# Hybrid attention and convolution layer with expert retrieval on eight cores: the last V tile ahead of the convolution means, the attention product between them

## The chip, the cores and the metric

The kernel runs on all eight NeuronCores of one Trainium2 chip, cores 0 to 3 on one die and 4 to 7 on the other. Each core computes 64 of the 512 positions and repeats for itself what it needs of the others (keys and values of all positions). The cores exchange nothing. The metric is the device time of one execution in microseconds (us), taken on the slowest core; lower is better.

## What is computed

One decoder layer with D = 1024, S = 512, batch 1, all in float32. Cut to what matters:

```python
xn = rmsnorm(x, ln_mix);  z = xn @ w_in           # q | k | v | forget gate | GLU value | GLU gate
q, k = rmsnorm(q), rmsnorm(k)                     # 8 heads of 64
F = cumsum(log_sigmoid(f_logit + b_f))
logits = q @ k.T * 64**-0.5 + F[t] - F[s]         # causal
y_attn = softmax(logits) @ v
u = a * sigmoid(g)                                # GLU, 512 channels
y_conv = silu(layernorm(causal_depthwise_conv(u, width 31) + conv_b))
h = x + concat(rmsnorm(y_attn), rmsnorm(y_conv)) @ w_out
# experts: 8 heads, product keys, top 16 of 128 x 128, softmax over the 16
h = h + sum_e gate_e * gelu(expert_u[e] . rmsnorm(h)) * expert_v[e]
h = h + sigmoid(rmsnorm(h) @ w_pl_gate) * (p @ w_pl_proj)
```

## The kernel before

Each engine has its own hand-written instruction stream, and every dependence is a counting semaphore (`wait_ge`). The order in which an engine's instructions are written is the order in which it runs them, so an instruction that waits holds up everything behind it on its engine.

**Stages.** A front part computes K, Q, the GLU halves, V, the attention, the convolution branch and the residual sum `h1`. After it come the expert retrieval (query projection, key scores, top-16 selection on VectorE), 128 gathers of 128 rows of 4 KB each by GpSimd (expert rows `u` and `v`, line 453), dot products on VectorE (line 916), weighted sums on TensorE (line 1233), and last the gate and the output.

**K and V in three products.** K and V are projected for all 512 positions. Activations and weights are split in a high and a low part (`xhi`, `xlo`, `whi`, `wlo`); ScalarE makes the high part of a weight tile (`split_hi`), VectorE the low part (`split_lo`), and TensorE sums three products per piece (lines 963 to 965). V comes in four weight tiles, `token_tile(CC)` to `token_tile(CC + 3)`, of 24 matmuls each; four token groups `t` accumulate over all tiles in PSUM banks 4 to 7 (`VBANK`). The last tile signals `v_mm` after each group. ScalarE (t = 0, 2) and VectorE (t = 1, 3) then scale each bank into `vv`.

**Attention.** With logits in banks 0 to 3, VectorE takes the row maximum (`row_max`), ScalarE the exponential with its row sum in `den`, VectorE the reciprocal `rden` and the product `pr * rden` (`probs`, lines 668 to 672). TensorE transposes `pr` (`probs_transpose`), ScalarE copies the result out (`probs_out`), and the product with `vv` goes to bank 4 (line 1128, `att_mm`). VectorE multiplies its diagonal blocks with a gain into `yap` (line 802).

**Convolution branch.** GpSimd forms eight products of window and taps (`prod`, line 435) in two buffers; VectorE reduces each to 32 outputs of `y` (`conv_sums`, line 655), so that product n waits for sum n - 2. Then `y` gets its bias (line 783). The layer norm follows in steps counted by `ln_steps`: channel mean of `y` on TensorE (`mean`, line 969), `yc = y - mean` on VectorE (line 786), square on ScalarE, mean of squares on TensorE, root on ScalarE, reciprocal, products and the add of the shift on VectorE, sigmoid on ScalarE, product, and `ycp`, which the second half of the output projection reads. Each branch's own norm is a scale per token (`token_mean`, a root on ScalarE, `rgrp`), applied when the halves of the projection, `project(0)` and `project(1)` (line 1120), are added into `h1` (lines 817 and 824).

**Transfers.** SyncE issues all weight tiles into a ring of 16 slots (`raw`, line 369) as slots come free. `gate_w` lies over `xhi` and `xlo`, and the buffers of the gathers (`gbuf`) over `xr`, `whi` and `wlo`; so SyncE waits for the end of V (`v_mm`, line 355) before it issues six late tiles into `gbuf` (lines 357 and 359) and the last quarter of `gate_w` (line 335), and then for the first projection before four more ring tiles.

## Time and profile before

| | us |
|---|---|
| median of 3 runs | 369.14 |
| lowest and highest | 365.12, 370.86 |
| profiled execution | 361.17 |
| its span on the slowest core (core 3) | 359.4 |
| spans of the eight cores | 353.9 to 359.4 |

| engine | busy us | share of the span |
|---|---|---|
| TensorE (matmul) | 203.7 | 57% |
| VectorE | 188.7 | 53% |
| ScalarE | 76.3 | 21% |
| GpSimd | 177.7 | 49% |

The span runs from the first to the last instruction of a core; the time of the execution also holds what lies around it. The front part ends, on core 3, where `h1` is formed at 112.32 us, and the gathers begin at 127.86 us. In the profile, PE is TensorE, PEld its weight loads, DVE VectorE, ACT ScalarE, POOL GpSimd, and SPq the queue of SyncE. Times in a timeline are us from the span's start. The granted clock is a share of 2.4 GHz. Several instructions of one kind in a row are merged (x8), and adjacent instructions of one engine can overlap a little.

### The profile page before, as it was taken

To read this page: it belongs to the slowest core of one execution; us is meant where nothing else is said; L and a number is where in the kernel's file an instruction comes from. 1 tells how busy PE (TensorE), PEld (TensorE's weight loads), DVE (VectorE), ACT (ScalarE), POOL (GpSimd) and SP (SyncE) were. 2 spreads that over 40 slices of the span, in tenths; PEclk is the share of its full clock that TensorE was granted. 3 is DMA by queue.
4 is the path that set the end of the run, shared out by engine and by line. 5 is a ranking of instruction groups with operands and counts; after the bars stand their busy time and mean duration, and the time that the engine had idled before them with its cause. 6 is when DMAs were issued, how large, how long until landed. Compare 5 with 4: busy or idle time off the path is not lost.

```text
span 359.4 us, 3020 instructions; the slowest of 8 cores (353.9 to 359.4 us)
## 1 busy us (share of the span) xinstructions
PE 203.7 (57%) x1037; PEld 103.5 (29%) x1037; DVE 188.7 (53%) x397; ACT 76.3 (21%) x120; POOL 177.7 (49%) x172
## 2 busy tenths in 40 slices
PE   2899899992998884303950008760000009765784
PEld 1686447682864741201300002110000002111121
DVE  2557527996233687799508779016789571000011
ACT  4573346331351210405200014100000000000022
POOL 7237005455000066677578886564887667654000
PEclk9999899998899998555995557895555557999999
DMA  7999975996089249999999999999999999999500
GB/s 156 294 330 347 338 252 164 326 357 208 0 264 320 120 136 296 312 329 329 348 310 341 312 318 326 319 337 331 320 327 319 322 332 326 337 321 326 198 5 29
DMA packets 29311, 98.69 MB, mean 275 GB/s; under 512 B 3184, under 2 KB 4080, under 8 KB 29296
## 3 DMA queue, kind: packets, MB, share of 16 engines
q0 software_dynamic: 18432, 67.12, 57.2%
q1 hardware_dynamic: 10864, 31.39, 26.9%
q8 instruction: 8, 0.13, 0.1%
q14 instruction: 7, 0.06, 0.1%
HBM read 98.23 MB, written 0.26 MB: 274 GB/s over the span
## 4 chain that ended last, share of the span: by engine, by line
DMA 36%; PE 22%; POOL 13%; DVE 12%; issue 7%; SPq 6%; ACT 2%; POOLq 0%; DVEq 0%
DMA gbuf<-v_in,idx 20%; POOL gbuf L453 11%; DMA gbuf<-u_in,idx 10%; PE ps L1233 6%; DMA raw<-stream_in 5%; SPq L369 4%; PE ps L1049 2%; PE ps L1247 2%; PE ps L1169 2%; DVE both_p L672 2%; DVE y L655 2%; DVE junk L916 1%; POOL prod L435 1%; DVE wlo L645 1%; PE ps L1128 1%
## 5 line engine op out<-in xcount | busy, mean ns | idle before, releaser
L1233 PE MATMUL ps<-gbuf,dg 128*64 128x512 f32 x256 | 73.4, 684 | 120.2 <-DMA gbuf<-v_in,idx 68.8
L453 POOL DMA_INDIRECT gbuf<-u_in,idx x64 | 69.7, 1088 | 71.7 <-DVE idx L884 41.3
L916 DVE SCALAR_TENSOR_TENSOR junk<-gbuf,xn 128x1024 f32<-128x1024 f32 x64 | 78.5, 1226 | 50.5 <-issue 29.1
L453 POOL DMA_INDIRECT gbuf<-v_in,idx x64 | 69.4, 1084 | 31.7 <-issue 15.4
L1233 PEld LDWEIGHTS ps<-gbuf,dg 128*64 128x64 f32 x256 | 16.3, 150 | 176.7 <-issue 97.2
L435 POOL TENSOR_TENSOR prod<-uT,colc 128x992 f32<-128x992 f32 x8 | 19.9, 2492 | 32.8 <-DVE uT L764 23.5
L963 PE MATMUL ps<-whi,xlo 128*128 128x512 f32 x64 | 27.2, 425 | 9.3 <-DVE wlo L677 6.9
L964 PE MATMUL ps<-wlo,xhi 128*128 128x512 f32 x64 | 26.4, 412 | 0.0
L965 PE MATMUL ps<-whi,xhi 128*128 128x512 f32 x64 | 26.2, 409 | 0.0
L942 DVE TENSOR_TENSOR h<-ps,h 128x256 f32<-128x256 f32 x2 | 0.8, 420 | 47.4 <-PE ps L1233 47.4
L620 ACT ACTIVATE gel<-dot 128x16 f32<-128x16 f32 x4 | 0.9, 216 | 116.7 <-DVE junk L916 80.9
L963 PEld LDWEIGHTS ps<-whi,xlo 128*128 128x128 f32 x64 | 13.0, 203 | 12.7 <-DVE xlo L661 6.8
L965 PEld LDWEIGHTS ps<-whi,xhi 128*128 128x128 f32 x64 | 13.0, 202 | 3.0
L964 PEld LDWEIGHTS ps<-wlo,xhi 128*128 128x128 f32 x64 | 13.0, 204 | 2.7
L645 DVE TENSOR_TENSOR wlo<-raw,whi 128x1024 fp32r<-128x1024 f32 x7 | 10.4, 1483 | 2.3 <-ACT whi L465 2.2
L629 ACT ACTIVATE h2T<-ps 128x256 f32<-128x256 f32 x1 | 0.4, 383 | 50.0 <-PE ps L1151 50.0
L661 DVE SCALAR_TENSOR_TENSOR xlo<-xr,colc,xhi 128x512 fp32r<-128x512 f32 x8 | 5.9, 774 | 9.3 <-ACT xhi L472 9.2
L1169 PE MATMUL ps<-raw,h1g 128*64 128x256 f32 (+1 forms) x64 | 10.8, 489 | 0.0
L655 DVE TENSOR_REDUCE y<-prod 128x32 f32<-128x992 f32 x8 | 9.4, 1178 | 1.8 <-POOL prod L435 1.8
L1049 PE MATMUL ps<-raw,xno 128*64 128x512 f32 x32 | 8.8, 711 | 1.2 <-DMA raw<-stream_in 1.2
L425 POOL TENSOR_TENSOR xacc<-xacc,both_p 128x512 f32<-128x512 f32 x6 | 8.3, 1379 | 0.9
L625 ACT ACTIVATE gate_w<-gate_w,colc 128x1024 f32<-128x1024 f32 x8 | 8.5, 1133 | 0.0
(227 smaller groups left out, 292.0 us busy)
## 6 DMA issues: line engine op xcount, KB each, us to landing
raw<-stream_in SPq DMA_DIRECT2D x39, 512.0 KB, 13.0
gate_w<-gate_in SPq DMA_DIRECT2D x4, 1024.0 KB, 9.5
gbuf<-stream_in SPq DMA_DIRECT2D x6, 512.0 KB, 9.2
xr<-xT_in SPq DMA_DIRECT2D x3, 512.0 KB, 11.1
gbuf<-u_in,idx POOLq DMA_INDIRECT x64
gbuf<-v_in,idx POOLq DMA_INDIRECT x64
xr<-xT_in SPq DMA_DIRECT2D x2, 256.0 KB, 3.6
raw<-stream_in SPq DMA_DIRECT2D x2, 256.0 KB, 4.8
```

The lines of the kernel that those rows point to most:

```text
L369: sp.dma_start(raw[:, s % RING], stream[src]).then_inc(w_in[s % RING], 16)
L435: pool.tensor_tensor(prod[:, n % 2], window, taps, ALU.mult).then_inc(prod_done, 1)
L453: pool.indirect_dma_start(gbuf[:, m % GBUF], None, expert_u if rows == "u" else expert_v, bass.IndirectOffsetOnAxis(ap=idx[:, j, i:i + 1], ...
L645: dve.tensor_tensor(wlo[:, i % SPLIT], raw[:, s % RING], whi[:, i % SPLIT], ALU.subtract).then_inc(wlo_done, 1)
L655: dve.tensor_reduce(y[:, c, half * OWN // 2:(half + 1) * OWN // 2], prod[:, n % 2], AX.X, ALU.add).then_inc(conv_done, 1)
L916: dve.scalar_tensor_tensor(junk[:], gbuf[:, m % GBUF], 1.0, xn2[:], ALU.mult, ALU.mult, accum_out=dot[:, j, i:i + 1]).then_inc(dot_done, 1)
L963: pe.matmul(dst, w_lo, a_hi, start=first, stop=False)
L964: pe.matmul(dst, w_hi, a_lo, start=False, stop=False)
L965: return pe.matmul(dst, w_hi, a_hi, start=False, stop=last)
L1049: last = pe.matmul(ps[h * OWN:(h + 1) * OWN, 7].rearrange("p (m n) -> p m n", m=CC), xno[:, k, HALO:], raw[:, slot:slot + CC, k * P:(k + 1 ...
L1169: last = pe.matmul(ps[i * OWN:(i + 1) * OWN, bank, 0:n * P].rearrange("p (r n) -> p r n", r=n), h1g[:, half, c], part, start=(c == 0 and h ...
L1233: last = pe.matmul(ps[h * OWN:(h + 1) * OWN, 5], dg[:, j % 2, i], gbuf[:, m % GBUF, h * S:(h + 1) * S], start=(j == 0 and i == 0), stop=end)
```

## The change

On TensorE, `token_tile(CC + 3)` moves ahead of the mean of `y`, and the mean of squares moves behind the attention product. The token mean of the convolution branch goes to bank 7 in place of bank 3 and no longer waits for `ya_sd`. In the first V tile, two waits (`negf_done`, `qb_done`) move to the second and third token group. On ScalarE, `probs` scales the probabilities, one round behind the exponentials, and VectorE keeps the reciprocal alone (`probs_scale`). ScalarE's copies of `vv` move ahead of the first square, and VectorE's copies of `vv` ahead of `yc`, and `yap` ahead of the reciprocal of the layer norm. The whole diff:

```diff
@@ -537,11 +537,18 @@
             act.activation(bias[OWN:], negf, ACT.Copy).then_inc(neg_hi, 1)
             split_hi(V0 + 2)
 
+            def probs(j):
+                act.wait_ge(rden_done, j + 1)
+                act.activation(pr[:, j], pr[:, j], ACT.Copy, scale=rden[:, j:j + 1]).then_inc(pr_done, 1)
+
             for j in range(CC):
                 act.wait_ge(max_done, j + 1)
                 act.activation(pr[:, j], ps[:, j], ACT.Exp, bias=nmax[:, j:j + 1],
                                accum_out=den[:, j:j + 1]).then_inc(exp_done, 1)
+                if j:
+                    probs(j - 1)
             split_hi(V0 + 3)
+            probs(CC - 1)
 
             def probs_out(j):
                 act.wait_ge(pT_mm, j + 1)
@@ -552,11 +559,11 @@
             probs_out(1)
             probs_out(2)
             probs_out(3)
-            act.wait_ge(ln_steps, 2)
-            act.activation(ysq[:], yc[:], ACT.Square).then_inc(ysq_done, 1)
             for t in (0, 2):
                 act.wait_ge(v_mm, t + 1)
                 act.activation(vv[:, t], ps[:, VBANK[t]], ACT.Copy, scale=rb[:, t, 0:1]).then_inc(v_done, 1)
+            act.wait_ge(ln_steps, 2)
+            act.activation(ysq[:], yc[:], ACT.Square).then_inc(ysq_done, 1)
             act.wait_ge(ln_mm, 2)
             root(rstd[:], ps[:, 3, OWN:2 * OWN], ln=True).then_inc(ln_sd, 1)
             act.wait_ge(ya_out, 2)
@@ -571,7 +578,7 @@
             act.wait_ge(ya_mm, 1)
             root(rgrp[:, 0:1], ps[:, 3, 3 * OWN:3 * OWN + 1]).then_inc(ya_sd, 1)
             act.wait_ge(ln_mm, 3)
-            root(rgrp[:, 1:2], ps[:, 3, 2 * OWN:2 * OWN + 1]).then_inc(conv_sd, 1)
+            root(rgrp[:, 1:2], ps[:, 7, 0:1]).then_inc(conv_sd, 1)
             act.wait_ge(h1_done, 2)
             act.activation(wk[:], h1[:], ACT.Square, accum_out=sq[:, 0:1]).then_inc(h1sq_done, 1)
             act.wait_ge(h1_mm, 1)
@@ -665,11 +672,9 @@
                 dve.wait_ge(logits, j + 1)
                 dve.tensor_reduce(nmax[:, j:j + 1], ps[:, j], AX.X, ALU.max, negate=True).then_inc(max_done, 1)
 
-            def probs(j):
+            def probs_scale(j):
                 dve.wait_ge(exp_done, j + 1)
                 dve.reciprocal(rden[:, j:j + 1], den[:, j:j + 1]).then_inc(rden_done, 1)
-                dve.wait_ge(rden_done, j + 1)
-                dve.tensor_scalar(pr[:, j], pr[:, j], rden[:, j:j + 1], None, ALU.mult).then_inc(pr_done, 1)
 
             dve.wait_ge(cols_in, 16)
             x_lo(0)
@@ -775,31 +780,29 @@
             for j in range(CC):
                 if j + 1 < CC:
                     row_max(j + 1)
-                probs(j)
+                probs_scale(j)
                 conv_sums(1)
             split_lo(V0 + 3)
             conv_sums(3)
             dve.wait_ge(conv_done, 2 * CC)
             dve.tensor_tensor(y[:], y[:], gains(C_CB, CC, OWN), ALU.add).then_inc(ln_steps, 1)
+            for t in (1, 3):
+                dve.wait_ge(v_mm, t + 1)
+                dve.tensor_scalar(vv[:, t], ps[:, VBANK[t]], rb[:, t, 0:1], None, ALU.mult).then_inc(v_done, 1)
             dve.wait_ge(ln_mm, 1)
             dve.wait_ge(ln_steps, 1)
             dve.tensor_tensor(yc[:], y[:], all_chunks(ps[:, 3, 0:OWN], CC), ALU.subtract).then_inc(ln_steps, 1)
-
-
-            for t in (1, 3):
-                dve.wait_ge(v_mm, t + 1)
-                dve.tensor_scalar(vv[:, t], ps[:, VBANK[t]], rb[:, t, 0:1], None, ALU.mult).then_inc(v_done, 1)
+            dve.wait_ge(att_mm, 1)
+            for i in range(2):
+                rows = slice(i * DH, (i + 1) * DH)
+                gain = colc[rows, C_YA:C_YA + CC].unsqueeze(2).broadcast_to([DH, CC, OWN])
+                dve.tensor_tensor(yap[rows], diagonal(i), gain, ALU.mult).then_inc(ya_out, 1)
             dve.wait_ge(ln_sd, 1)
             dve.reciprocal(rstd[:], rstd[:]).then_inc(ln_steps, 1)
             dve.wait_ge(ln_steps, 3)
             dve.tensor_tensor(yc[:], yc[:], all_chunks(rstd[:], CC), ALU.mult).then_inc(ln_steps, 1)
             dve.wait_ge(ln_steps, 4)
             dve.tensor_tensor(yc[:], yc[:], gains(C_LG, CC, OWN), ALU.mult).then_inc(ln_steps, 1)
-            dve.wait_ge(att_mm, 1)
-            for i in range(2):
-                rows = slice(i * DH, (i + 1) * DH)
-                gain = colc[rows, C_YA:C_YA + CC].unsqueeze(2).broadcast_to([DH, CC, OWN])
-                dve.tensor_tensor(yap[rows], diagonal(i), gain, ALU.mult).then_inc(ya_out, 1)
             dve.wait_ge(ln_steps, 5)
             dve.tensor_tensor(yc[:], yc[:], gains(C_LB, CC, OWN), ALU.add).then_inc(ln_steps, 1)
             dve.wait_ge(csg_done, 1)
@@ -983,8 +986,10 @@
                 for t in range(TT):
                     if n == CC and t == 0:
                         pe.wait_ge(u_done, 2)
+                    if n == CC and t == 1:
+                        pe.wait_ge(negf_done, 1)
+                    if n == CC and t == 2:
                         pe.wait_ge(qb_done, 2)
-                        pe.wait_ge(negf_done, 1)
                     tok = slice(t * P, (t + 1) * P)
                     for c in range(2):
                         k, part = 2 * i + c, slice(c * DA, (c + 1) * DA)
@@ -1102,11 +1107,9 @@
             token_tile(CC + 2, VBANK, v_mm)
             probs_transpose(2)
             probs_transpose(3)
+            token_tile(CC + 3, VBANK, v_mm)
             pe.wait_ge(ln_steps, 1)
             mean(ps[:, 3, 0:OWN], ones_a, y, CC).then_inc(ln_mm, 1)
-            token_tile(CC + 3, VBANK, v_mm)
-            pe.wait_ge(ysq_done, 1)
-            mean(ps[:, 3, OWN:2 * OWN], ones_a, ysq, CC).then_inc(ln_mm, 1)
 
             def project(group, bank, src):
 
@@ -1128,6 +1131,8 @@
                     last = pe.matmul(ps[:, 4, j * P:(j + 1) * P], vv[:, t, j * P:(j + 1) * P], pT[:, j, t],
                                      start=(t == 0), stop=(t == TT - 1))
             last.then_inc(att_mm, 1)
+            pe.wait_ge(ysq_done, 1)
+            mean(ps[:, 3, OWN:2 * OWN], ones_a, ysq, CC).then_inc(ln_mm, 1)
             for c in range(CC):
                 for h in range(2):
                     last = pe.matmul(ps[h * OWN:(h + 1) * OWN, 2, c * P:(c + 1) * P], xo[:, h * CC + c, HALO:], ident[:],
@@ -1139,8 +1144,7 @@
             pe.wait_ge(ln_sd, 1)
             token_mean(ps[:, 3, 3 * OWN:3 * OWN + 2], yasq).then_inc(ya_mm, 1)
             pe.wait_ge(ysq_done, 2)
-            pe.wait_ge(ya_sd, 1)
-            token_mean(ps[:, 3, 2 * OWN:2 * OWN + 2], ysq).then_inc(ln_mm, 1)
+            token_mean(ps[:, 7, 0:2], ysq).then_inc(ln_mm, 1)
             pe.wait_ge(yc_done, 1)
             project(1, 1, ycp)
 
```

## Rows read from the trace of the kernel before

**Rows 1.** The page's section 4, the chain of work that ended last, by line.

```profile
DMA gbuf<-v_in,idx 20%; POOL gbuf L453 11%; DMA gbuf<-u_in,idx 10%; PE ps L1233 6%; DMA raw<-stream_in 5%; SPq L369 4%; PE ps L1049 2%; PE ps L1247 2%; PE ps L1169 2%; DVE both_p L672 2%; DVE y L655 2%; DVE junk L916 1%; POOL prod L435 1%; DVE wlo L645 1%; PE ps L1128 1%
```

**Rows 2.** Timeline of TensorE, core 3: start us, duration us, instruction [idle before <- what ended it].

```profile
74.51 1.03 PE L1086 MATMUL ps<-ident,both_p 128*128 128x128 f32 x8
75.30 0.47 PE L963 MATMUL ps<-whi,xlo 128*128 128x512 f32 x1
...
80.87 1.03 PE L1086 MATMUL ps<-ident,both_p 128*128 128x128 f32 x8
88.27 1.97 PE L969 MATMUL ps<-y,ones_a 128*128 128x64 f32 x8 [6.36 <-DVE y L783]
89.99 0.77 PE L963 MATMUL ps<-whi,xlo 128*128 128x512 f32 x1
...
97.12 1.00 PE L969 MATMUL ps<-ysq,ones_a 128*128 128x64 f32 x8
98.13 3.84 PE L1128 MATMUL ps<-both_p,xr 128*128 128x128 f32 x32
...
106.42 0.65 PE L975 MATMUL ps<-ones_a,qn 128*64 128x2 f32 x16
108.07 0.63 PE L975 MATMUL ps<-ones_a,ysq 128*64 128x2 f32 x16 [0.99 <-ACT rgrp L469]
```

**Rows 3.** Windows of core 3: length, busy us of each engine, TensorE clock, transfer share, GB/s.

```profile
88.30:93.40 5.10, 5.10 (x16) 4.42 (x17) 0.42 (x1) 0.88 (x2) 0.00 (x0) 0.50 0.00 1
200.00:345.00 145.00, 56.15 (x192) 11.74 (x192) 63.02 (x129) 7.86 (x11) 86.66 (x79) 0.72 0.94 309
```

**Rows 4.** Timeline of VectorE, core 3.

```profile
70.95 1.92 DVE L672 TENSOR_SCALAR both_p<-both_p,rden 128x512 f32<-128x512 f32 x1
72.80 1.17 DVE L655 TENSOR_REDUCE y<-prod 128x32 f32<-128x992 f32 x1
...
81.27 1.21 DVE L645 TENSOR_TENSOR wlo<-raw,whi 128x1024 fp32r<-128x1024 f32 x1
...
97.32 0.75 DVE L791 TENSOR_SCALAR xr<-ps,rms 128x512 f32<-128x512 f32 x1 [1.98 <-PE ps L965]
...
99.55 0.42 DVE L797 TENSOR_TENSOR yc<-yc,colc 128x256 f32<-128x256 f32 x1
102.01 0.88 DVE L802 TENSOR_TENSOR yn<-ps,colc 64x256 f32<-64x256 f32 x2 [2.03 <-PE ps L1128]
...
112.32 0.88 DVE L824 SCALAR_TENSOR_TENSOR h<-ps,rgrp,xacc 128x256 f32<-128x256 f32 x2 [3.13 <-PE ps L1120]
```

**Rows 5.** Timeline of GpSimd, core 3, a convolution product.

```profile
70.39 2.19 POOL L435 TENSOR_TENSOR prod<-uT,colc 128x992 f32<-128x992 f32 x1 [1.53 <-DVE y L655]
```

**Rows 6.** Timeline of ScalarE, core 3.

```profile
102.92 0.78 ACT L564 ACTIVATE qn<-ps 64x256 f32<-64x256 f32 x2 [4.44 <-DVE yn L802]
103.71 1.28 ACT L566 ACT_TABLE_LOAD   x1
105.01 0.42 ACT L566 ACTIVATE qsq<-yc 128x256 f32<-128x256 f32 x1
...
113.23 0.63 ACT L576 ACTIVATE xacc<-h 128x512 f32<-128x512 f32 x1 [4.24 <-DVE h L824]
```

**Rows 7.** Issues of line 357, the late query tiles, core 3.

```profile
L357 SPq DMA_DIRECT2D gbuf<-stream_in x4: 328/430/1542, 97.3 to 98.6; - x4
...
DMA to landing us min/median/max: 5.4/7.6/9.8
```

**Rows 8.** Spans and mean granted TensorE clock of two of the eight cores.

```profile
core 2: 353.9 us, clock 0.815
core 3: 359.4 us, clock 0.815
```

**Rows 9.** Timeline of GpSimd, first expert gather, core 2 and then core 3.

```profile
124.38 1.18 POOL L453 DMA_INDIRECT gbuf<-u_in,idx  x1 [41.42 <-DVE idx L884]
...
127.86 1.18 POOL L453 DMA_INDIRECT gbuf<-u_in,idx  x1 [41.33 <-DVE idx L884]
```

## The prediction, made before the changed kernel was run

> **What bounds the kernel now.** I read the page's chain of work that ended last first. The largest items are the transfers of the expert rows v and u of the last stage, 20% and 10% of the span, with GpSimd's issues of them, 11% [rows 1]. The change touches nothing there, so the question splits in two: how much earlier is the front part done, and does an earlier front part pull the end with it?
>
> For the front part I read the TensorE timeline of the slowest core, core 3, and looked for places where it waits. In the stretch from the third V tile to the residual sum there are two waits [rows 2]. The transposes of the last probabilities start at 80.87 us; by the spacing of the earlier pair (74.51 to 75.30, 0.8 us) they free the engine at about 81.7. Then it stands still, 6.36 us by the row, until VectorE's `y` is ready at 88.27. Only then does it run the channel mean of `y` (88.27 to 89.99) and the last V tile (89.99 to 97.12), the mean of squares and the attention product (from 98.13). The second wait is 0.99 us ahead of the token mean of `ysq` at 108.07, and ends with ScalarE's root. The windows show what the first wait does beyond its length: from 88.3 to 93.4 us TensorE's granted clock is 0.50, the 1.2 GHz level [rows 3]. The operands of the last V tile are there long before: its low part is made by VectorE at 81.27, taking 1.21 us [rows 4], so done at 82.5, while the matmuls wait until 89.99 behind the mean. So the path is VectorE's and GpSimd's convolution until 88.27 and TensorE's own work after that, up to `h1` at 112.32 [rows 4].
>
> **TensorE's new order, and the sum.** Only the places of existing instructions change; no matmul is added. Working forward from 81.7:
> The last V tile follows the transposes at once. Its price at full clock is that of the third V tile, from 75.30 to 80.87, 5.57 us [rows 2], against 7.13 us before. It ends at 87.2.
> The mean of `y` then costs what the warm mean of squares costs, 97.12 to 98.13, 1.01 us, against 1.72 us cold [rows 2]. It ends at 88.2. It needs `y`, which I take to be ready before 87.2 (below).
> The attention product needs all four V tiles scaled. The last scaling is a VectorE instruction of 0.75 us [rows 4] that starts when the V tile ends, so it is done at about 88.2, under the mean of `y`. From the attention product's start to the end of what follows (transposes of x, first half of the output projection) the row takes 98.13 to 106.42, 8.29 us; one mean of squares of 1.01 us now lies inside it. So 88.2 + 8.3 + 1.0 = 97.5.
> The first token mean takes 0.65 us; from the start of the second one, 108.07, over the second half of the projection to `h1` at 112.32 are 4.25 us [rows 2, 4]. The wait on the root (0.99 us) is gone, because the second mean now goes to another bank. So 97.5 + 0.65 + 4.25 = 102.4, against 112.32.
> The gain on the path is 9.9 us: 6.6 of waiting in front of `y` (6.36 by the row, and 0.2 to 0.3 by which the tile can follow its transposes sooner), 7.13 − 5.57 = 1.6 for the tile's clock, 1.72 − 1.01 = 0.7 for the mean's, and 1.0 for the root.
>
> **VectorE and GpSimd.** The product of GpSimd takes 2.19 us, starting at 70.39, and VectorE's scaling of the probabilities that starts at 70.95 lasts 1.92 us, to 72.87, just past the product's end at 72.58 [rows 4, 5]. I read it so that the two exclude each other and VectorE waits inside its instruction. Taking the scaling from VectorE removes three such stretches from its queue, so that GpSimd's next product is no longer held up by late sums. The last five products then run nearly back to back from about 69.9: 5 × 2.19 = 11.0, plus 1.2 for one collision with the last low part, plus the last sum of 1.17 [rows 4] and the add of the bias, about 0.4: `y` at 83.7. The unknown is how much of the order survives. Upper bound: nothing is gained and `y` comes at 88.2 as now, 1.0 us after the V tile's end, which costs 1.0 of the 9.9. The low part of the last tile is at worst where it is now, 82.5, which costs 0.8 instead (the tile is then late, and `y` is hidden again). With `y` at 83.7 the low part is ready near 78 and both cost nothing. The lower bound of this edit is the better end, nothing: TensorE is busy until 87.2 either way. I take nothing. The gain is therefore TensorE's order; the ScalarE edit only buys its slack, 3.5 us.
>
> **ScalarE.** It gets four scalings of 128x512. Before has no such instruction in this form. Nearest is the square of `h1`, the same size and also from SBUF, 0.63 us, which I take; the bounds are 0.42, the sigmoid of half the columns, and twice that, 0.84 [rows 6]. Each stands between two exponentials whose row maxima come some 2 us apart or more, and the first is due at TensorE only when the second V tile ends, about 74.5, the last two at 80.87. Behind them in ScalarE's queue stand the last tile's high part and the copies `probs_out`. All four together are 2.5 us; done near 75.5, they are 5 us ahead of their reader, so nothing. If that cover went, it would be at most four times 0.84, 3.4.
>
> **The layer norm behind attention.** This is the one place where work moves onto a thin cover. The mean of squares ends at 93.0. From it hang root, reciprocal and two products (in the trace 98.13 to 99.97, 1.84 us [rows 2, 4]), the add of C_LB (0.42), sigmoid (0.42 [rows 6]), two more products and the square; `yap` (0.88 [rows 4]) is now ahead of them but ready at 92.9, so it delays nothing. On ScalarE the two squares of attention (0.78) and the table load for the sigmoid, 1.28 us [rows 6], stand behind the root (an estimate of 0.35: what the 1.84 us leave beside the VectorE steps). VectorE is at the sigmoid's input by 95.3; ScalarE by 93.4 + 0.8 + 1.3 = 95.5, and ScalarE decides: sigmoid done at 96.0, `ycp` and the second square at 96.9. TensorE asks for the square at about 98.1, after the first projection. The slack is 1.2 us. Bounds: nothing as taken; and the chain of 3.9 us at one and a half times, 1.95, so 0.7 us of loss.
>
> The row has the sigmoid's load begin at 103.71 and last 1.28 us, with the activation right behind it at 105.01 [rows 6]. The Trainium skill (ScalarE: Activation LUTs, What ACT_TABLE_LOAD costs) adds a drain of about 1.38 us to each switch, 2.66 us in all. By the row the sum stays; by the rule `ycp` would come at 98.3 and the sum would lose 0.2 us.
>
> **Queues.** SyncE waits for the last V tile before it issues the query and projection tiles, the last quarter of `gate_w`, and, after the first projection, four more tiles. That wait ends with the tile, 9.9 us earlier. In the window after 88.30 the transfer share is 0.00 [rows 3], so everything issued before has landed by then and the tiles at 87.2 meet a nearly empty queue. In the trace the four query tiles are issued at 97.3 to 98.6 and land at most 9.8 us later [rows 7], by 108.4, with their reader behind `h1`, whose last half is written until 113.2 [rows 4]; both sides move alike and at least 4.8 us of slack stay. GpSimd's queue is only its products and then the gathers, which wait for indices. At the start of the first V tile two waits move one and two tiles back; TensorE may start a little sooner, but the logits behind it wait for VectorE's `neg_lo`, so nothing (and no loss, as both waits are met by then).
>
> **Does the end follow?** The first gather is issued at 127.86 on core 3, whose span is 359.4, and at 124.38 on core 2, whose span is 353.9 [rows 8, 9]. From first gather to end: 231.5 and 229.5 us. The core that starts 3.5 us earlier ends 5.5 us earlier, although both read the same memory. The transfer share from 200 to 345 us is 0.94 at 309 GB/s [rows 3]: a stage at its own rate, moved as a whole. I take one to one, with 2 us either way from the two cores' difference.
>
> The profiled execution took 361.17 us around a span of 359.4; less 9.9, 351.3. The runs shown have a median of 369.14, 8 us above it (365.12 to 370.86), so I put the same 9.9 under the median: 359.2.
>
> **The rivals.** (Two per cent, about what a measurement of this kernel can tell from no change, is 7.4 us.)
> *Likeliest, 0.74: the front part is 9 to 10 us shorter and the end follows.* 359.2; its own range is 354 to 363.
> *The end doesn't follow, 0.12.* The gathers of eight cores share memory; if the chip's rate, not a core's start, sets the end, the gain is partly waited for again. For it: share 0.94. Against it: the two cores above. Half the gain lost gives 364.2.
> *The layer norm becomes the wait, 0.06.* With its squares behind the attention product, each of its steps is late at once. It takes over once the chain is 1.2 us longer than the 3.9; at twice its length the loss is 2.7, time 361.9.
> *The change doesn't do what it says, 0.03.* The low part or `y` stays as late as now; the loss is 1 us and the clock stays up: 360.2. It would be seen, but not in the time.
> *Slower, 0.05: the gather stage lengthens.* Eight cores whose front parts are bound by TensorE alone arrive with more equal phases and the gather rate falls. The stage is 217 us (127.86 to 345); 4.6% more eats the gain, and from 8% on (17.3 us) the kernel is over 2% slower; at 8.5% it is 377.7. Against it: cores already start within 3.5 us of one another.
>
> Faster by over 2% needs a gain of 7.4: the likeliest case gives that but for some 0.06 of it, and the third and fourth add some 0.04: 0.72. Within 2%: 0.24. Slower: 0.04. The range runs from 353.0 (gain 11.9 with the end 2 us ahead, and the runs' own spread of some 4 us below the median) to 366.0 (half the gain lost, plus that spread upward).
>
> **What would show it.** Right: no TensorE wait between the transposes and the attention product and a granted clock of 1.00 there; `y` ready before the V tile ends; `h1` near 102.4; the first gather near 118 on the slowest core; the same 230 us from there to the end. Wrong: a wait ahead of the second half of the projection that ends with VectorE or ScalarE (layer norm), scalings on ScalarE well above 0.7 us, a late `y`, or first gathers 10 us earlier with ends that aren't.

## The result, and the profile after

| | before | after |
|---|---|---|
| median time, us | 367.13 (4 runs, 364.53 to 370.86) | 356.20 (4 runs, 348.96 to 362.03) |
| profiled execution, us | 361.17 | 350.45 |
| its span on the slowest core, us | 359.4 (core 3) | 348.6 (core 5) |
| spans of the eight cores, us | 353.9 to 359.4 | 341.6 to 348.6 |

The ratio of after to before is 0.963, with a 95% interval of 0.957 to 0.968. The kernel is faster, by 10.9 us between the medians (their own ratio is 0.970) and 10.8 between the two spans. In some executions two or more cores of the chip run at a lower granted clock; the ratios leave out the slowest of these executions, the medians do not, and the distances and spans compared below are those of cores that keep their clock.

The page of the changed kernel, its span, section 1 (busy us, share, instructions) and section 4 (the chain that ended last, by engine and by line), answers to [rows 1]:

```profile
span 348.6 us, 3018 instructions; the slowest of 8 cores (341.6 to 348.6 us)
...
PE 202.2 (58%) x1037; PEld 101.4 (29%) x1037; DVE 182.7 (52%) x393; ACT 78.8 (23%) x124; POOL 181.7 (52%) x172
...
DMA 33%; PE 31%; another core or an unknown queue 11%; POOL 9%; SPq 5%; issue 4%; DVE 3%; ACT 2%; POOLq 0%; DVEq 0%; ACTq 0%
DMA gbuf<-v_in,idx 20%; POOL gbuf L453 9%; PE ps L1237 8%; DMA gbuf<-u_in,idx 8%; DMA raw<-stream_in 6%; SPq L369 4%; PE ps L966 2%; PE ps L968 2%; PE ps L1173 2%; PE ps L967 2%; PE ps L1251 2%; PE ps L1054 2%; PE ps L1123 2%; PE ps L1131 1%
```

The expert rows `v` are again the largest item, 20% of a shorter span, and the rows `u` have 8%. No convolution or layer norm line of VectorE or GpSimd is left in the list of lines, and TensorE's own lines (L966 to L968, the three products) have entered it. Three of the eight cores answer to [rows 8]:

```profile
core 2: 343.2 us, clock 0.830
core 3: 345.9 us, clock 0.834
...
core 5: 348.6 us, clock 0.813
```

The TensorE timeline of the slowest core, core 5, over the stretch of [rows 2] (start us, duration us, instruction):

```profile
78.00 1.03 PE L1091 MATMUL ps<-ident,both_p 128*128 128x128 f32 x8
78.79 0.48 PE L966 MATMUL ps<-whi,xlo 128*128 128x512 f32 x1
...
84.34 1.00 PE L972 MATMUL ps<-y,ones_a 128*128 128x64 f32 x8
85.35 3.84 PE L1131 MATMUL ps<-both_p,xr 128*128 128x128 f32 x32
89.03 1.00 PE L972 MATMUL ps<-ysq,ones_a 128*128 128x64 f32 x8
...
90.89 3.60 PE L1123 MATMUL ps<-raw,yn 128*64 128x512 f32 x16
94.32 0.58 PE L978 MATMUL ps<-ones_a,qn 128*64 128x2 f32 x16
94.75 0.61 PE L978 MATMUL ps<-ones_a,ysq 128*64 128x2 f32 x16
95.22 1.06 PE L1123 MATMUL ps<-raw,yn 128*64 128x512 f32 x4
```

No row has an idle time in brackets, nor has any of the rows left out up to the second half of the projection: the waits of 6.36 and 0.99 us of [rows 2] are gone. The second pair of transposes starts at 78.00, the mean of `y` at 84.34, the attention product at 85.35, the second token mean at 94.75. The windows (columns as in [rows 3]) show the clock:

```profile
78.00:88.00 10.00, 10.00 (x64) 8.89 (x63) 3.54 (x5) 4.17 (x6) 0.64 (x1) 1.00 0.67 232
...
200.00:340.00 140.00, 64.53 (x217) 13.84 (x219) 57.88 (x123) 10.14 (x15) 84.51 (x76) 0.74 0.89 300
```

Over the last V tile it is 1.00, the 2.4 GHz level, where [rows 3] had 0.50. VectorE on the same core, answering to [rows 4]:

```profile
72.42 2.07 DVE L652 TENSOR_TENSOR wlo<-raw,whi 128x1024 fp32r<-128x1024 f32 x1
...
79.90 0.42 DVE L788 TENSOR_TENSOR y<-y,colc 128x256 f32<-128x256 f32 x1
...
84.55 0.75 DVE L791 TENSOR_SCALAR xr<-ps,rms 128x512 f32<-128x512 f32 x1 [1.98 <-PE ps L968]
...
89.23 0.88 DVE L799 TENSOR_TENSOR yn<-ps,colc 64x256 f32<-64x256 f32 x2 [3.42 <-PE ps L1131]
...
99.00 0.88 DVE L827 SCALAR_TENSOR_TENSOR h<-ps,rgrp,xacc 128x256 f32<-128x256 f32 x2 [2.65 <-PE ps L1123]
```

`y` is ready at 80.3, 4.0 us before its mean is taken. The low part of the last tile is made at 72.42 and takes 2.07 us in place of 1.21; GpSimd's products run beside it. `h1` starts at 99.00. ScalarE, answering to [rows 6], with one of the four scalings (L542), the second square and the root:

```profile
68.12 0.71 ACT L542 ACTIVATE both_p<-both_p,rden 128x512 f32<-128x512 f32 x1
...
93.31 0.41 ACT L577 ACTIVATE ysq<-yc 128x256 f32<-128x256 f32 x1
93.74 1.28 ACT L469 ACT_TABLE_LOAD   x1
95.03 0.64 ACT L469 ACTIVATE rgrp<-ps,epsc 128x1 f32<-128x1 f32 x2
```

and GpSimd, answering to [rows 5] and [rows 9], with five products in a row and the first gather:

```profile
66.95 11.69 POOL L435 TENSOR_TENSOR prod<-uT,colc 128x992 f32<-128x992 f32 x5 [0.94 <-DVE y L662]
114.59 1.18 POOL L453 DMA_INDIRECT gbuf<-u_in,idx  x1 [35.95 <-DVE idx L887]
```

Five products take 11.69 us, 2.34 each, in one row without a wait for VectorE between them.

Two distances serve as the yardstick for all that follows, both read from such timelines on each core: from the first logits matmul to the start of `h1`, and from the second pair of transposes to `h1`. On core 3 before they are 112.32 − 64.60 = 47.7 and 31.45 us; on core 5 after, 99.00 − 61.74 = 37.26 and 21.00. Before, the first one lies between 47.1 and 48.6 us over the eight cores (the clock comes back at different moments in the last V tile), median 47.8; after, it is 37.25 to 37.28 on six cores and 37.8 on cores 0 and 1, whose granted clock is 0.83 and 0.84 from 95 to 100 us. The front part gains 10.5 us by it.

### The profile page after: what moved, and what is told of

The parts are those of the page before. It is cut to its first block, busy times and chain, and to the rows that moved or that the text cites. A ratio compares the mean times of both kernels' runs of the same rounds, so it can differ in the third digit from the quotient of the medians.

```text
span 348.6 us, 3018 instructions; the slowest of 8 cores (341.6 to 348.6 us)
## 1 busy us (share of the span) xinstructions
PE 202.2 (58%) x1037; PEld 101.4 (29%) x1037; DVE 182.7 (52%) x393; ACT 78.8 (23%) x124; POOL 181.7 (52%) x172
## 4 chain that ended last, share of the span: by engine, by line
DMA 33%; PE 31%; another core or an unknown queue 11%; POOL 9%; SPq 5%; issue 4%; DVE 3%; ACT 2%; POOLq 0%; DVEq 0%; ACTq 0%
DMA gbuf<-v_in,idx 20%; POOL gbuf L453 9%; PE ps L1237 8%; DMA gbuf<-u_in,idx 8%; DMA raw<-stream_in 6%; SPq L369 4%; PE ps L966 2%; PE ps L968 2%; PE ps L1173 2%; PE ps L967 2%; PE ps L1251 2%; PE ps L1054 2%; PE ps L1123 2%; PE ps L1131 1%
## 5 line engine op out<-in xcount | busy, mean ns | idle before, releaser
L1237 PE MATMUL ps<-gbuf,dg 128*64 128x512 f32 x256 | 76.3, 714 | 100.5 <-DMA gbuf<-v_in,idx 65.5
L453 POOL DMA_INDIRECT gbuf<-u_in,idx x64 | 74.8, 1168 | 60.3 <-DVE idx L887 35.9
L453 POOL DMA_INDIRECT gbuf<-v_in,idx x64 | 68.2, 1065 | 38.3 <-PE ps L1237 23.4
L1237 PEld LDWEIGHTS ps<-gbuf,dg 128*64 128x64 f32 x256 | 16.7, 155 | 159.5 <-issue 73.2
L966 PE MATMUL ps<-whi,xlo 128*128 128x512 f32 x64 | 26.5, 415 | 7.6 <-DVE wlo L682 7.6
L968 PE MATMUL ps<-whi,xhi 128*128 128x512 f32 x64 | 25.9, 405 | 0.0
L966 PEld LDWEIGHTS ps<-whi,xlo 128*128 128x128 f32 x64 | 12.7, 198 | 10.6 <-issue 8.0
L1185 PE MATMUL ps<-ident,qt 128*128 128x128 f32 x8 | 2.2, 368 | 20.2 <-issue 19.2
L968 PEld LDWEIGHTS ps<-whi,xhi 128*128 128x128 f32 x64 | 12.7, 199 | 2.8
L967 PEld LDWEIGHTS ps<-wlo,xhi 128*128 128x128 f32 x64 | 12.7, 199 | 2.6
L652 DVE TENSOR_TENSOR wlo<-raw,whi 128x1024 fp32r<-128x1024 f32 x7 | 11.2, 1606 | 1.6 <-ACT whi L465 1.5
L1173 PE MATMUL ps<-raw,h1g 128*64 128x256 f32 (+1 forms) x64 | 10.8, 489 | 0.0
L1195 PE MATMUL ps<-keys,qp 128*128 128x128 f32 x16 | 3.9, 381 | 10.3 <-ACT qp L598 6.6
L592 ACT ACTIVATE qt<-ps 128x256 f32<-128x256 f32 x4 | 1.4, 383 | 33.0 <-remote 26.6
## 6 DMA issues: line engine op xcount, KB each, us to landing
gate_w<-gate_in SPq DMA_DIRECT2D x4, 1024.0 KB, 10.1
```

The source lines that it names most:

```text
L453: pool.indirect_dma_start(gbuf[:, m % GBUF], None, expert_u if rows == "u" else expert_v, bass.IndirectOffsetOnAxis(ap=idx[:, j, i:i + 1], ...
L652: dve.tensor_tensor(wlo[:, i % SPLIT], raw[:, s % RING], whi[:, i % SPLIT], ALU.subtract).then_inc(wlo_done, 1)
L966: pe.matmul(dst, w_lo, a_hi, start=first, stop=False)
L967: pe.matmul(dst, w_hi, a_lo, start=False, stop=False)
L968: return pe.matmul(dst, w_hi, a_hi, start=False, stop=last)
L1173: last = pe.matmul(ps[i * OWN:(i + 1) * OWN, bank, 0:n * P].rearrange("p (r n) -> p r n", r=n), h1g[:, half, c], part, start=(c == 0 and h ...
```

## The experiments

**What the gain is on other chips: the changed kernel twice more.** No edit.

> The changed kernel once more, as the measure for the three runs beside it on the same chip. From the two traces the gain is 10.8 us of span (359.4 to 348.6); from the times, ratio 0.963, it is 13.6 us of 367. If the surplus of the times over the traces was chance, the ratio now is near 0.970 (10.8 of 361); if it is real, 0.963 again.

> The changed kernel a third time. The traces say 10.5 us less from the logits to h1 on every core that keeps its clock, 2.9% of 367; the first measurement said 3.7%, with an interval of 3.2 to 4.3%. If the front part is all there is, the ratio is 0.971, within 0.96 to 0.98; if the gather stage got shorter too, the ratio is 0.963 again and the stage from the first gather to the end is 2 to 3 us shorter than in the kernel before.

The first of these gave 356.63 against 366.87 us, a ratio of 0.972, by the median of only two executions against six, so without an interval; over all its executions the medians are 362.82 and 368.96. The second gave 361.27 against 367.63 and a ratio of 0.984, 0.977 to 0.991. Neither repeats 0.963. The first is near the 0.970 expected if the surplus was chance. The second lies 1.3% above its 0.971 and outside the 0.96 to 0.98 given for it, and its interval doesn't clear 2%. The slowest core sets the time, and in each of the six executions of the second measurement at least two cores have a mean granted clock below 0.80: in the profiled one, cores 6 and 7 have 0.779 and 0.772 and spans of 356.8 and 357.7 us, the other six 346.1 to 351.0. Taking for each core only those executions in which its mean granted clock was 0.80 or more, and the difference of the median spans of before and after, the median gain over the eight cores is 10.2 us on the first chip and 10.6 us on the second (single cores 9.1 to 12.7; with bounds from 0.78 to 0.81 the medians lie between 10.2 and 11.3). That agrees with the 10.5 of the yardstick. From the logits to `h1` the traces repeat 37.26 to 37.29 on twelve of sixteen cores; the other four have a lower clock in a part of that stretch or all of it, and 38.0 to 43.8. The front part's gain is thus the same on cores that keep their clock; what a time shows of it depends on the slowest core's.

**TensorE's order without ScalarE's scaling.** In the changed kernel, `probs` goes back to VectorE:

```diff
-                act.activation(pr[:, j], pr[:, j], ACT.Copy, scale=rden[:, j:j + 1]).then_inc(pr_done, 1)
+                dve.wait_ge(rden_done, j + 1)
+                dve.tensor_scalar(pr[:, j], pr[:, j], rden[:, j:j + 1], None, ALU.mult).then_inc(pr_done, 1)
```

> The changed kernel with the probabilities scaled on VectorE again; TensorE's new order stays. Theory (TensorE's order is the gain, ScalarE's scaling only buys slack): the low part of the last V tile comes some 0.8 us after the transposes, y about 1 us after the V tile; h1 at most 1.0 us later than in the changed kernel, ratio within 0.003 of it. Rival (the freed VectorE is the gain): h1 4 us or more later, as y is 4 to 5 us later.

Measured: 38.73 us from logits to `h1` and 22.48 from the transposes, so 1.5 us later than in the changed kernel; ratio to before 0.970 (0.963 to 0.977), which can't be told from the changed kernel's 0.972 on the same chip, and 8.6 us of gain by the cores' spans, against 10.2. TensorE and VectorE on core 0:

```profile
77.69 1.03 PE L1086 MATMUL ps<-ident,both_p 128*128 128x128 f32 x8
79.37 0.50 PE L961 MATMUL ps<-whi,xlo 128*128 128x512 f32 x1 [0.65 <-DVE wlo L645]
...
85.20 1.10 PE L967 MATMUL ps<-y,ones_a 128*128 128x64 f32 x8
86.53 3.84 PE L1126 MATMUL ps<-both_p,xr 128*128 128x128 f32 x32 [0.21 <-DVE xr L786]
```

```profile
74.60 2.49 DVE L672 TENSOR_SCALAR both_p<-both_p,rden 128x512 f32<-128x512 f32 x1
...
78.11 1.21 DVE L645 TENSOR_TENSOR wlo<-raw,whi 128x1024 fp32r<-128x1024 f32 x1
...
84.72 0.43 DVE L783 TENSOR_TENSOR y<-y,colc 128x256 f32<-128x256 f32 x1
85.07 1.40 DVE L786 TENSOR_SCALAR xr<-ps,rms 128x512 f32<-128x512 f32 x2
```

Both theories are off, the first by half a microsecond, the rival by far. The 1.5 us have three parts. The largest is the low part of the last tile: it is ready at 79.32, TensorE waits 0.65 us for it, and the tile starts 1.68 us behind the transposes in place of 0.79, so 0.9 later. `y` is ready at 85.15, 0.2 us behind the tile's end, and with it the mean is 0.3 later still. The last 0.3 is what was left out: the add of the bias (L783) stands ahead of the two scalings of V (L786), which now wait for it, and the attention product waits 0.21 us for them; it starts 1.33 us behind the start of the mean in place of 1.01. TensorE's order without the ScalarE edit (with the bank and VectorE's order that belong to it) gains 47.8 − 38.7 = 9.1 us over the kernel before.

**ScalarE's scaling alone.** The kernel before, with only `probs` moved to ScalarE:

```diff
+            def probs(j):
+                act.wait_ge(rden_done, j + 1)
+                act.activation(pr[:, j], pr[:, j], ACT.Copy, scale=rden[:, j:j + 1]).then_inc(pr_done, 1)
...
-                dve.tensor_scalar(pr[:, j], pr[:, j], rden[:, j:j + 1], None, ALU.mult).then_inc(pr_done, 1)
```

> The kernel before with one edit alone: the probabilities scaled on ScalarE, one round behind the exponentials; TensorE's and the rest of VectorE's order as before. Then the mean of y still stands ahead of the last V tile, and y, 4.5 us earlier, shortens the 6.4 us wait to some 2. Theory: alone this edit gains 4.5 us if the clock still falls and 6.8 if a wait of 2 us leaves it up (1.6 for the tile and 0.7 for the mean); together with TensorE's order it adds at most 1. Rival (ScalarE's edit only buys slack in any order): less than 1 us here too.

```profile
78.99 1.03 PE L1091 MATMUL ps<-ident,both_p 128*128 128x128 f32 x8
81.34 1.10 PE L974 MATMUL ps<-y,ones_a 128*128 128x64 f32 x8 [1.32 <-DVE y L788]
...
87.84 1.00 PE L974 MATMUL ps<-ysq,ones_a 128*128 128x64 f32 x8
```

```profile
81.40:90.00 8.60, 8.60 (x50) 7.47 (x51) 2.66 (x5) 3.39 (x5) 0.00 (x0) 1.00 0.57 206
```

The rows are TensorE's on core 3, then the window of the last V tile. The wait for `y` is 1.32 us in place of 6.36, the granted clock behind it is 1.00, the mean starts 2.35 us behind the transposes. Logits to `h1` are 40.3 us: 7.5 us of gain by an edit of four instructions, 7.4 by the cores' spans, where the theory had 6.8 for a clock that stays up; the mean of `y` comes 5.05 us nearer to the transposes, not 4.5. The rival is out. The two edits are worth 9.1 and 7.5 alone and 10.5 together, because both remove the same wait and the same slow stretch.

**Does VectorE's scaling wait for GpSimd?** In the kernel before, GpSimd's products cover 2 of the 31 taps, over a buffer filled with zeros once:

```diff
-                pool.tensor_tensor(prod[:, n % 2], window, taps, ALU.mult).then_inc(prod_done, 1)
+                pool.tensor_tensor(prod[:, n % 2][:, :, 0:2], window_2, taps[:, :, 0:2], ALU.mult).then_inc(prod_done, 1)
```

> The kernel before with GpSimd's convolution products cut to 2 of 31 taps (over a buffer set to zero once), so this part of the convolution is left out; VectorE's order is as before. Theory (VectorE's scaling of the probabilities waits inside its instruction while GpSimd's product runs): the four scalings take some 0.4 to 0.5 us each in place of 0.55, 1.92, 1.89 and 2.49; the sums, which aren't held up, stay at 1.17. Rival (the scaling is slow by itself, or by transfers): they stay near 1.9.

The four scalings on VectorE, core 0:

```profile
65.14 0.49 DVE L677 TENSOR_SCALAR both_p<-both_p,rden 128x512 f32<-128x512 f32 x1
...
67.43 0.48 DVE L677 TENSOR_SCALAR both_p<-both_p,rden 128x512 f32<-128x512 f32 x1
...
69.71 0.49 DVE L677 TENSOR_SCALAR both_p<-both_p,rden 128x512 f32<-128x512 f32 x1
...
71.40 0.62 DVE L677 TENSOR_SCALAR both_p<-both_p,rden 128x512 f32<-128x512 f32 x1
```

They take 0.49, 0.48, 0.49 and 0.62 us, where they took 0.55, 1.92, 1.89 and 2.49 beside GpSimd's full products. The sums are at 1.17 to 1.18 in both. The scaling isn't slow by itself. That it waits inside its own instruction until the product ends is the reading that fits the long ones: in the kernel before, on core 3, the second to the fourth end 0.28 or 0.29 us after GpSimd's product does (72.87 behind 72.58).

**The smaller edits, each taken back alone** in the changed kernel.

```diff
+            pe.wait_ge(ya_sd, 1)
-            token_mean(ps[:, 7, 0:2], ysq).then_inc(ln_mm, 1)
+            token_mean(ps[:, 3, 2 * OWN:2 * OWN + 2], ysq).then_inc(ln_mm, 1)
```

> The changed kernel with the second token mean back in bank 3 and its wait on the root of the first (ya_sd). In the changed trace (core 5) the root of the attention branch starts at 95.03, behind a table load from 93.74, and the second token mean starts at 94.75. Theory (TensorE sets the time): the mean waits until about 95.4, so h1 is 0.6 us later than in the changed kernel, not the 1.0 that the sum took for this part. Rival (hidden): h1 as in the changed kernel.

```profile
97.17 0.63 PE L978 MATMUL ps<-ones_a,ysq 128*64 128x2 f32 x16 [0.54 <-ACT rgrp L469]
```

On core 5, TensorE waits 0.54 us for the root, and the transposes are 21.70 us ahead of `h1` in place of 21.00, on all four cores of the second die, which keep 1.00 there. The bank is worth 0.7 us there.

`yap` behind the layer norm's reciprocal and products on VectorE:

```diff
-            dve.wait_ge(att_mm, 1)
-            for i in range(2):
...
             dve.wait_ge(ln_sd, 1)
...
+            dve.wait_ge(att_mm, 1)
+            for i in range(2):
...
             dve.wait_ge(ln_steps, 5)
```

> The changed kernel with VectorE's gain product of the attention result (yap) back behind the reciprocal and the two products of the layer norm, as before. Then yap is done near 92.8 on core 5's clock, in place of 90.1, and the first half of the projection, which starts at 90.89, waits. Theory (the new VectorE order matches TensorE's and is needed): h1 1.9 us later, with a TensorE wait ended by yap. Rival: the layer norm, not yap, is the thin cover, and its being earlier makes up for it: h1 less than 0.5 us later.

```profile
96.93 3.72 PE L1123 MATMUL ps<-raw,yn 128*64 128x512 f32 x16 [1.67 <-DVE yn L805]
```

From the transposes to `h1` it is 22.96 us in place of 21.00 on cores 4, 5 and 6, 1.96 later, with a wait of 1.67 us ahead of the first projection (the row is core 5's). VectorE's order is needed, as its own theory had it.

The mean of squares ahead of the attention product:

```diff
             mean(ps[:, 3, 0:OWN], ones_a, y, CC).then_inc(ln_mm, 1)
+            pe.wait_ge(ysq_done, 1)
+            mean(ps[:, 3, OWN:2 * OWN], ones_a, ysq, CC).then_inc(ln_mm, 1)
```

> The changed kernel with the mean of squares back ahead of the attention product; the last V tile stays first. TensorE must then wait for yc and its square: mean of y ends near 85.4 on core 5, square near 86.3. Theory: TensorE waits 0.9 us there and nothing else moves, h1 0.9 us later. Rival (the layer norm behind attention was the thin cover): the earlier layer norm gives back part of it, h1 at most 0.3 us later.

```profile
87.03 1.00 PE L972 MATMUL ps<-y,ones_a 128*128 128x64 f32 x8
88.99 1.10 PE L972 MATMUL ps<-ysq,ones_a 128*128 128x64 f32 x8 [0.96 <-ACT ysq L566]
```

The wait is 0.96 us and `h1` 1.24 us later (22.24, on cores 4 and 5; the rows are core 5's). The layer norm, now ahead of the attention product, gives nothing back: behind it, it was not the wait.

The two waits of the first V tile back on its first token group:

```diff
                     if n == CC and t == 0:
                         pe.wait_ge(u_done, 2)
+                        pe.wait_ge(qb_done, 2)
+                        pe.wait_ge(negf_done, 1)
```

> The changed kernel with the two waits of the first V tile (negf_done, qb_done) back on its first token group. Theory (the logits wait for VectorE's neg_lo in either case): the tile starts some 0.9 us later, the 0.97 us wait ahead of the logits is gone, and from the logits on nothing moves, h1 within 0.2 us. Rival: TensorE's earlier start counts, h1 0.8 us later.

On the four cores with a granted clock of 0.99 to 1.00 during that tile the logits start 0.10 us behind the end of the bias's low part, exactly as in the changed kernel (64.37 to 64.47 on core 0; 61.64 to 61.74 on core 5 of the changed one). The edit moves nothing there. On the other four cores, whose clock is 0.81 during the tile, the logits start 0.92 to 0.94 us behind it (64.00 to 64.93 on core 5), while the kernel with the squares first, which keeps the moved waits, has 0.10 or 0.11 on the same cores of the same chip (63.80 to 63.91 on core 5, at 0.81 too): there the moved waits hide 0.8 us of the slower tile. `h1` itself can't be compared on the first four cores, whose clock falls to 0.81 in a later V tile.

**Does the end follow the front part?** The changed kernel held ahead of `h1` by n maximum instructions on a tile that nothing reads any more, n = 8 and 4:

```diff
+            for n in range(8):
+                dve.wait_ge(held, n)
+                dve.tensor_tensor(ksq[:], ksq[:], ksq[:], ALU.max).then_inc(held, 1)
```

> The changed kernel with VectorE held ahead of h1 by eight maximum instructions of 128x1024 on a dead tile, one after the other, some 9.8 us in all. It asks whether the end follows the front part. Theory (the gather stage has a length of its own, 229 to 234 us from first gather to end in both traces): every core's first gather and end are 9.8 us later, and the time is that of the changed kernel plus 9.8. Rival (the chip's gather rate sets the end): the end moves by half or less, and the stage from the first gather to the end is 5 us or more shorter.

> The changed kernel held ahead of h1 by four maximum instructions of 128x1024 on VectorE, 4.9 us plus one start, on the same chip as the changed kernel itself. Theory (the gather stage has its own length): first gather and end both some 5 us later than in the changed kernel, plus at most 2 us if the clock falls in the hold; stage length within 1 us of its. Rival (the chip's gather rate sets the end): the end moves by 2.5 us or less.

| | changed (3 traces) | held 4 | held 8 |
|---|---|---|---|
| logits to `h1`, us | 37.27 | 42.37 | 47.41 |
| `h1` to first gather, us, median core | 15.6 | 17.4 | 17.4 |
| first gather to end, us, median core | 230.5, 234.7, 233.2 | 233.8 | 232.4 |
| gain of the cores' spans on before, us | –, 10.2, 10.6 | 2.5 | −1.2 |
| ratio to before | 0.963, 0.972, 0.984 | 0.987 (0.976 to 0.998) | 1.004 (0.994 to 1.014) |

The holds cost 5.1 and 10.1 us, and 1.8 more behind `h1`. By the spans the end moves 8.1 us (held 4 against the changed kernel on its chip) and about 11.6 (held 8, on a third chip, against the mean of 10.4), for 6.9 and 11.9 of hold. The stage behind the first gather keeps its length, within what it varies between chips. Held by 8, the changed kernel takes the time of the one before. The rival, a chip's rate that sets the end, is out for a shift of all eight cores together, which is what the change is; a single core that starts earlier was not tried. The 1.8 us are TensorE's, here on core 4 of the kernel held by 4, where the stretch is 16.7 us:

```profile
104.94 1.11 PE L1160 MATMUL ps<-ident,h 128*128 128x128 f32 x4 [5.79 <-DVE h L832]
...
106.60 4.67 PE L1178 MATMUL ps<-gbuf,h1g 128*64 128x256 f32 x32
```

```profile
104.40:115.00 10.60, 9.07 (x74) 6.17 (x76) 3.59 (x14) 1.75 (x5) 0.00 (x0) 0.80 0.25 88
```

After 5.79 us of idle time the query projection's 32 matmuls take 4.67 us, against 3.67 in the changed kernel, and the mean granted clock is 0.80 over 10.6 us, against 1.00. On core 0, where the stretch is 17.9 us, they take 5.82.

**A further step.** One group of the second V tile ahead of the logits, where TensorE waits 0.97 us for the low part of the bias:

```diff
             token_tile(CC, VBANK, v_mm)
+            token_tile(CC + 1, VBANK, v_mm, range(1))
...
-            token_tile(CC + 1, VBANK, v_mm)
+            token_tile(CC + 1, VBANK, v_mm, range(1, TT))
```

> A possible improvement of the changed kernel: the first of the four token groups of the second V tile (6 matmuls, 1.4 us) is issued ahead of the logits, where TensorE waits 0.97 us for the low part of the bias (trace of the changed kernel, core 5, wait ahead of 61.74). Its low part is ready at 60.92. Theory (TensorE alone sets the time up to h1): the wait is filled, the logits are 0.4 us later, hidden by VectorE's 3.3 us of slack, and h1 comes 0.9 us earlier. Rival (the logits set the order on VectorE): h1 no earlier or 0.4 us later.

```profile
61.76 0.50 PE L966 MATMUL ps<-whi,xlo 128*128 128x512 f32 x1 [0.21 <-DVE wlo L652]
...
63.25 1.02 PE L1102 MATMUL ps<-xr,qb 128*128 128x512 f32 x2
```

The rows are core 3's. From the start of the low part of the bias to `h1` it takes 37.34 to 37.37 us on all eight cores, against 38.05 in the changed kernel: 0.70 earlier, not the 0.9 expected, as 0.21 us of waiting for the tile's low part stay. The cores' spans are 11.2 us below before, 1.0 more than the changed kernel on the same chip. By the trace it is faster than the changed kernel; by the times (ratio to before 0.980, 0.973 to 0.987; lowest 355.35 against 356.04 for the changed kernel) the step is too small to be told apart.

## Why the prediction held, and where it didn't

The time, 356.2, lies inside the range of 353.0 to 366.0 and 3.0 below the figure of 359.2. Of these 3.0, 2.0 are no merit or fault of the sum: with a fourth execution the median of the kernel before fell from 369.14 to 367.13. The other 1.0 is the gain, 10.9 between the medians for a forecast 9.9; by the yardstick it is 10.5. That the first measurement clears 2% is in part luck: the third one of the same kernel doesn't, and the forecast had put nothing down for the clock of the slowest core. Point by point:

- **The waits in front of `y`, the tile, the mean.** Right. From the transposes to the mean of `y` it was 6.4 by the sum, 6.34 in the trace; the mean 1.01 in both.
- **From the attention product to the first token mean.** The sum had 9.3, the trace 8.97; the first token mean is followed after 0.43 us, not 0.65. These two make the 0.5 by which the transposes came nearer to `h1` than forecast (21.00 for 21.5). The term was taken by adding a mean of 1.01 us to a row of 8.29; in the new order the mean takes 0.93 from its start to the next one's, and the other three together 8.04. Why they are shorter was not tried.
- **The root, 1.0.** Mis-sized: putting it back costs 0.7. The 0.99 of the row held for the old order, where the root starts 1.24 us behind the first token mean (106.42 to 107.66 on core 3); in the new one it starts 0.71 us behind it (94.32 to 95.03).
- **"The ScalarE edit only buys its slack", bounded at 1.0.** This step failed, in size and in sense. With TensorE's order the edit is worth 1.5. The prediction priced a late low part (0.8, with `y` hidden again) or a late `y` (1.0), one or the other; the run has 0.9 for the low part, 0.3 for `y` behind it, and 0.3 for VectorE's scalings of V, which queue behind `y` and had no price. Without TensorE's order the edit is worth 7.5, so most of the 9.9 could have been had by either edit.
- **GpSimd and VectorE exclude each other.** Right as far as it was tried: without the long products VectorE's scalings are short. `y` was forecast 3.5 us ahead of the tile's end, and is 4.0 ahead of its mean; the low part of the last tile did collide with a product, as the sum had it, and was there 3.5 us before the second transposes began.
- **ScalarE's scaling, 0.63 between 0.42 and 0.84.** It takes 0.71, and it did not matter: ScalarE is through by 72.1, 6 us before the second pair of transposes.
- **The layer norm's slack, 1.2.** The second square ends at 93.72 and its token mean starts at 94.75: 1.0. The sigmoid's table load was followed at once by its activation (91.07, 1.28 us, activation at 92.38). By the rule of the Trainium skill (ScalarE: Activation LUTs, What ACT_TABLE_LOAD costs), 1.38 us more of drain behind a load, it would by estimate have been a wait of 0.4. The trace disagrees with the rule here, as in [rows 6].
- **The end follows one to one.** Right for all cores together, by the two holds and by the cores' spans.
- **The first tile's waits, nothing.** Right at a granted clock of 1.00; at 0.81 they are worth 0.8 us up to the logits.

Of the rivals, the half-lost gain is out by the spans; the layer norm as the wait is out by the earlier squares. The longer gather stage didn't show: 229 to 234 us after, 229.5 to 232.4 before. On the two other chips it is 231 to 238 us after, with no trace of the kernel before beside it, but the gains of the spans, 10.2 and 10.6, leave no room for a longer stage.

## What to carry to other kernels

When an engine waits for one result with independent work behind it in its queue, moving the work ahead removes the wait and the slow clock after it; count the clock with the wait, here 2.3 of the 10.5 us. Two edits that shorten the same wait don't add up: price each alone and both together before saying which one is the gain. Where VectorE and GpSimd share a stretch, look for VectorE instructions that take a multiple of their other durations, and give them to ScalarE; what that is worth depends on the wait that is left, here 7.5 us or 1.5.

## What was not expected

The granted clock shows 0.81 over long stretches, between its two levels, and often on a pair of cores. In the trace of the changed kernel's third measurement, the same window on core 6 and then on core 4 of one die (columns as in [rows 3]):

```profile
66.00:78.00 12.00, 12.00 (x46) 8.79 (x45) 10.90 (x15) 7.53 (x15) 11.07 (x5) 0.81 0.93 331
```

```profile
66.00:78.00 12.00, 12.00 (x58) 9.81 (x57) 10.16 (x13) 6.63 (x13) 11.07 (x6) 1.00 0.95 303
```

Cores 6 and 7 have 0.81 from 50 us to beyond `h1`, and cores 0 to 5 have 0.99 or 1.00 there. From the logits to `h1` the two take 43.8 us, the six 37.3. The Trainium skill (TensorE: Matmul & The Clock Gate, Seeing it yourself) describes a limit of 13/16 for a whole die; the ratio agrees with 0.81, the extent doesn't in this execution, as cores 4 and 5 of the same die keep 1.00. It does in the four traces with the root's wait back, `yap` late, the squares first and the first waits back, where all four cores of the first die have 0.81 from 80 to 85 us.

ScalarE's edit alone has 44.4 us on its cores with that clock and 40.3 on the others, TensorE's order without it 43.7 and 38.7, and the changed kernel 43.8 and 37.3. The losses are 4.1, 5.0 and 6.5: a front part without gaps has more to lose there, and at 0.81 the 1.5 us of the ScalarE edit are gone. That fits the ratios of 0.972 and 0.984, but was not tried by itself, and no trace has the kernel before on such cores. Why a given pair is chosen in an execution, and why the first measurement came out at 0.963, stays open.
